# Gate projection in 512-column matmuls, output product split in three, and two moves in the token mixer

## What was changed

The gate chunks use two groups of 512 columns over the 1,024 real tokens, and leave out the meta tokens' columns. `w_out` is loaded in four parts during `merge` into spent rows of `cT`, rounded to fp32r by ScalarE; `route` forms its low part on VectorE, splits each tile of the mixed rows into a high and a low part, and makes the product as three fp32r products. `xn` of `route` lies in `cT` now. TensorE waits for `route`'s small loads only ahead of the first router product, and the last tile's transpose stands ahead of the ranks before it. In `mix`, the row maximum is taken over four heads before the first masked update and over the other four behind it, and the key norm of the next block stands behind the fourth masked update instead of the third.

```diff
 # project, TensorE
+            def chunk(n, u, spans):
...
+                for g, (at, width) in enumerate(spans):
+                    for k in range(KD):
+                        for a, b in ((wh, xh), (wl, xh), (wh, xl)):
+                            last = pe.matmul(ps[:, u, g, 0:width], a[:, u, k], b[:, k, at:at + width],
...
+            with pe.Fori(0, MIXED) as i:
                 for u in range(2):
...
+                    chunk(2 * i + u, u, [(g * GROUP, GROUP) for g in range(NGROUPS)])
+            with pe.Fori(MIXED, STEPS) as i:
+                for u in range(2):
+                    chunk(2 * i + u, u, [(META, SEQ // 2), (META + SEQ // 2, SEQ // 2)])
 # project, ScalarE
             def take_gate(n, u):
                 act.wait_ge(mm, n + 1)
-                act.activation(raw[:, u, 1:1 + TG].rearrange("p (g j) -> p g j", g=NGROUPS),
-                               ps[:, u, :, 0:GROUP], ACT.Tanh, scale=0.5).then_inc(ev, 1)
+                act.activation(raw[:, u, 1 + META:1 + T].rearrange("p (g j) -> p g j", g=2),
+                               ps[:, u, 0:2], ACT.Tanh, scale=0.5).then_inc(ev, 1)
 # mix, VectorE
                 if not first:
                     v.wait_ge(s["lgt"], HEADS * m + HEADS)
-                    link(v.tensor_reduce(mx, lg[:, :, :], AX.X, ALU.max))
-                    link(v.tensor_tensor(mx, mx, sink[:, :], ALU.max))
-                    link.add(v.tensor_scalar(nmx, mx, -1.0, None, ALU.mult))
-                    link(v.tensor_tensor(dsk, sink[:, :], mx, ALU.subtract))
-                    v.sem_inc(s["mx"], 1)
+                    link.add(v.tensor_reduce(mx[:, 0:4], lg[:, 0:4], AX.X, ALU.max))
...
+                    if l == 1 and not first:
+                        link(v.tensor_reduce(mx[:, 4:8], lg[:, 4:8], AX.X, ALU.max))
+                        link(v.tensor_tensor(mx, mx, sink[:, :], ALU.max))
+                        link.add(v.tensor_scalar(nmx, mx, -1.0, None, ALU.mult))
+                        link(v.tensor_tensor(dsk, sink[:, :], mx, ALU.subtract))
+                        v.sem_inc(s["mx"], 1)
...
-                    if l == 3 and prep:
+                    if l == (3 if first else 4) and prep:
                         key_norm(i + 1)
 # merge, SyncE
-            sp.dma_start(t["wout"][:, :, :], d["w_out"].rearrange("l (c p) n -> p (l c) n", p=P)).then_inc(t["wout_loaded"], 16)
+                if 3 <= j < 7:
+                    k = 2 * (j - 3)
+                    wo = d["w_out"].rearrange("l (c p) n -> p (l c) n", p=P)
+                    sp.wait_ge(al_done, 4 * K2)
+                    sp.dma_start(cT[:, source[k]:source[k] + 2, 0:D], wo[:, k:k + 2]).then_inc(t["wout_loaded"], 16)
 # merge, ScalarE
+                if j >= 4:
+                    act.wait_ge(t["wout_loaded"], 16 * (j - 3))
+                    for k in range(2 * (j - 4), 2 * (j - 3)):
+                        act.activation(t["wout"][:, k], cT[:, source[k], 0:D], ACT.Copy).then_inc(t["wout_high"], 1)
+            act.wait_ge(t["wout_high"], KD)
 # route, ScalarE
-                act.activation(ms[:, u], cT[:, CH_MIX:CH_MIX + KD, bass.ds(P + n * P, P)], ACT.Copy).then_inc(msr, 1)
+                act.activation(msh[:, u], cT[:, CH_MIX:CH_MIX + KD, bass.ds(P + n * P, P)], ACT.Copy).then_inc(msr, 1)
 # route, VectorE
+            def low(n, u):
+
+                v.wait_ge(msr, n + 1)
+                v.tensor_tensor(msl[:, u], cT[:, CH_MIX:CH_MIX + KD, bass.ds(P + n * P, P)], msh[:, u].bitcast(F32), ALU.subtract).then_inc(mlo, 1)
...
+            low(0, 0)
+            for k in range(KD):
+                v.tensor_tensor(woutl[:, k], cT[:, wout_raw[k], 0:D], wout[:, k].bitcast(F32), ALU.subtract).then_inc(wlo, 1)
+            low(1, 1)
+            v.wait_ge(ld, 8 * 16)
             link = Chain(v, own, 3)
+            v.wait_ge(wlo, KD)
             norm(0, 0, 0, link)
+            low(2, 0)
             norm(1, 1, 0, link)
...
+                    low(n + 2, (k + 1) % 2)
                     norm(n + 1, k, i + 1, link)
 # route, TensorE
-            pe.wait_ge(ld, 8 * 16)
-            pe.wait_ge(t["wout_loaded"], 16)
...
                     for k in range(KD):
-                        last = pe.matmul(ps_h[u][:, hf * 512:hf * 512 + 512], ms[:, u, k], wout[:, k, hf * 512:hf * 512 + 512],
-                                         start=(k == 0), stop=(k == KD - 1))
+                        pe.matmul(ps_h[u][:, c], msh[:, u, k], wout[:, k, c], start=(k == 0), stop=False)
+                    pe.wait_ge(mlo, n + 1)
+                    for k in range(KD):
+                        pe.matmul(ps_h[u][:, c], msl[:, u, k], wout[:, k, c], start=False, stop=False)
+                    for k in range(KD):
+                        if first:
+                            pe.wait_ge(wlo, k + 1)
+                        last = pe.matmul(ps_h[u][:, c], msh[:, u, k], woutl[:, k, c], start=False, stop=(k == KD - 1))
...
             product(1, 1)
+            pe.wait_ge(ld, 8 * 16)
             router(0)
...
+            turn(NB - 1, (NB - 1) % 2)
             ranks(NB - 2)
-            turn(NB - 1, (NB - 1) % 2)
             router(NB - 1)
             ranks(NB - 1)
```

More of the change, by code:

```diff
@@ L335, in _ @@
         def _(pe):
-            with pe.Fori(0, STEPS) as i:
-                for u in range(2):
[L338 to L348, removed]
+            def chunk(n, u, spans):
+                pe.wait_ge(wl_done, n + 1)
+                pe.wait_ge(ev, n + 1)
+                for g, (at, width) in enumerate(spans):
+                    for k in range(KD):
+                        for a, b in ((wh, xh), (wl, xh), (wh, xl)):
+                            last = pe.matmul(ps[:, u, g, 0:width], a[:, u, k], b[:, k, at:at + width],
+                                             start=(k == 0 and a is wh and b is xh), stop=(k == KD - 1 and b is xl))
+                last.then_inc(mm, 1)
+            with pe.Fori(0, MIXED) as i:
+                for u in range(2):
+                    chunk(2 * i + u, u, [(g * GROUP, GROUP) for g in range(NGROUPS)])
+            with pe.Fori(MIXED, STEPS) as i:
+                for u in range(2):
+                    chunk(2 * i + u, u, [(META, SEQ // 2), (META + SEQ // 2, SEQ // 2)])
         @block.scalar
@@ L1297, in route @@
 def route(nc, sems, t, d):
-    names = "r_ld r_x0 r_x1 r_ms r_mm r_h r_sq r_m r_sd r_xn r_st0 r_st1 r_tp r_xt r_lg r_e r_ex r_oh r_rk r_v r_to r_sc"
-    ld, x0, x1, msr, mm, hd, sqd, msd, sdd, xnd, st0, st1, tp, xt, lgd, eg, ex, oh, rk, own, to, sct = sems(*names.split())
+    names = "r_ld r_x0 r_x1 r_ms r_mm r_h r_sq r_m r_sd r_xn r_st0 r_st1 r_tp r_xt r_lg r_e r_ex r_oh r_rk r_ml r_wl r_v r_to r_sc"
+    ld, x0, x1, msr, mm, hd, sqd, msd, sdd, xnd, st0, st1, tp, xt, lgd, eg, ex, oh, rk, mlo, wlo, own, to, sct = sems(*names.split())
     NV = t["route_count"]
@@ L1306, in route @@
         wout = t["wout"]
+        wout_raw = [CH_Q + k for k in range(KD // 2)] + [CH_RR + k for k in range(KD // 2)]
         wr = sb("w_router", [P, KD, NG + E])
@@ L1310, in route @@
         iota, before, ones = sb("iota", [P, E]), sb("before", [P, P]), sb("ones", [P, P])
-        ms = sb("ms", [P, 2, KD, P])
+        woutl = sb("wout_low", [P, KD, D], F32R)
+        msh, msl = sb("msh", [P, 2, KD, P], F32R), sb("msl", [P, 2, KD, P], F32R)
         xb = sb("xb", [P, 2, D])
         h1 = sb("h1", [P, 2, D])
-        xn = sb("xn2", [P, NB, D])
+        xn = cT[:, 0:NB, 0:D]
         xdest = sb("xdest", [P, NB, TOPK], I32)
@@ L1407, in _ @@
             v.sem_inc(lgd, 1)
-            v.wait_ge(ld, 8 * 16)
+            def low(n, u):
+                v.wait_ge(msr, n + 1)
+                v.tensor_tensor(msl[:, u], cT[:, CH_MIX:CH_MIX + KD, bass.ds(P + n * P, P)], msh[:, u].bitcast(F32), ALU.subtract).then_inc(mlo, 1)
             def norm(n, u, pair, link):
@@ L1478, in _ @@
             base = 3 + link.n
-            with v.Fori(0, STEPS - 1) as i:
+            with v.Fori(0, STEPS - 2) as i:
                 link = Chain(v, own, i * NV + base)
@@ L1486, in _ @@
             assert link.n == NV, link.n
-            link = Chain(v, own, (STEPS - 1) * NV + base)
+            link = Chain(v, own, (STEPS - 2) * NV + base)
+            for k in range(2):
+                n = NB - 3 + k
+                if n + 2 < NB:
+                    low(n + 2, (k + 1) % 2)
+                norm(n + 1, k, STEPS - 1, link)
+                ranks(n - 1, link)
+                router(n, link)
             ranks(NB - 2, link)
@@ L1503, in _, with product @@
         def _(pe):
-            pe.wait_ge(ld, 8 * 16)
-            pe.wait_ge(t["wout_loaded"], 16)
             pe.wait_ge(own, 3)
-            def product(n, u, turned=True):
+            def product(n, u, turned=True, first=False):
                 pe.wait_ge(msr, n + 1)
@@ L1515, in product @@
                         turn(n - 1, (u + 1) % 2)
+                    c = slice(hf * 512, hf * 512 + 512)
                     for k in range(KD):
```

(13 more changed lines are left out.)

## The computation

```python
for l in range(DEPTH):
    xn = rmsnorm(h, norm_mix_g[l])
    cols = xn @ w_in[l]
    ...
    gate_c = cols[..., ATT_COLS + RWKV_COLS:]
    ...
    att_out = sliding_window_attention(q, k, v, attn_sinks[l]) @ w_o_attn[l]
    rwkv_out = rwkv7_time_mix(rwkv_c, shift_mu[l], w0[l], ...) @ w_o_rwkv[l]
    gates = jax.nn.sigmoid(gate_c.reshape(B, T, N_BRANCH, D_MODEL))
    merged = gates[:, :, 0] * att_out + gates[:, :, 1] * rwkv_out
    h = h + merged @ w_out[l]
    h = h + hierarchical_moe(rmsnorm(h, norm_ffn_g[l]), ...)
h = rmsnorm(h, norm_final_g)
return h[:, N_META:]
```

## Where the time went without the edit

| what | us |
|---|---|
| median of three runs (lowest, highest) | 1760.02 (1758.44, 1768.93) |
| the profiled execution | 1764.77 |
| its span in the profile | 1762.8 |
| PE busy | 1534.3 |
| DVE busy | 668.8 |
| ACT busy | 560.2 |

### Its profile

One profiled execution on the slowest core, in us unless ns is written; L12 is line 12 of the kernel. 1 busy time (PEld: TensorE's weight loads), 2 busy tenths in 40 slices (PEclk: granted clock), 3 DMA queues, 4 the chain that ended last, 5 costly groups with the idle time before them and its releaser, 6 DMA issues. The chain is left out here.

```text
span 1762.8 us, 29839 instructions
## 1 busy us (share of the span) xinstructions
PE 1534.3 (87%) x11358; PEld 1166.5 (66%) x11358; DVE 668.8 (38%) x1386; ACT 560.2 (32%) x1217; POOL 71.6 (4%) x94
## 2 busy tenths in 40 slices
PE   2899999999768888888888879979948999999966
PEld 2899999999657676676676667835534544455422
DVE  3433232111157466565655626414342111111116
ACT  6211111111144465465465452013311111111104
POOL 0000000000001100100110100000010000000011
PEclk9899999999877798888888889989968999999988
DMA  3311111222105045135236205523339999999955
GB/s 122 67 48 39 45 54 59 95 91 88 67 1 123 10 115 123 39 86 123 52 73 158 61 23 168 192 66 148 150 133 416 369 367 365 367 364 373 362 221 236
DMA packets 230948, 267.01 MB, mean 151 GB/s; under 512 B 147504, under 2 KB 193328, under 8 KB 217536
## 3 DMA queue, kind: packets, MB, share of 16 engines
q1 hardware_dynamic: 226240, 248.73, 42.8%
q0 software_dynamic: 4608, 16.78, 2.4%
HBM read 185.79 MB, written 79.69 MB: 151 GB/s over the span
## 5 line engine op out<-in xcount | busy, mean ns | idle before, releaser
L346 PE MATMUL proj_ps<-xh,wh 128*128 128x348 f32 x864 | 279.8, 324 | 7.9 <-DVE wl L395 7.9
L346 PE MATMUL proj_ps<-xh,wl 128*128 128x348 f32 x864 | 279.3, 323 | 0.0
L346 PE MATMUL proj_ps<-xl,wh 128*128 128x348 f32 x864 | 278.9, 323 | 0.0
L1719 PE MATMUL hh_ps<-w_gu,xT 128*128 128x512 f32 x512 | 228.4, 600 | 3.1 <-DMA w_gu<-in_e_up 3.1
L1719 PEld LDWEIGHTS hh_ps<-w_gu,xT 128*128 128x128 f32 x512 | 96.5, 193 | 112.5 <-issue 108.9
L346 PEld LDWEIGHTS proj_ps<-xh,wh 128*128 128x128 f32 x864 | 163.4, 189 | 8.2 <-DVE wl L395 8.2
L346 PEld LDWEIGHTS proj_ps<-xl,wh 128*128 128x128 f32 x864 | 163.7, 189 | 0.0
L346 PEld LDWEIGHTS proj_ps<-xh,wl 128*128 128x128 f32 x864 | 163.5, 189 | 0.0
L395 DVE TENSOR_TENSOR wl<-w_in_sb,wh 128x1024 fp32r<-128x1024 f32 x36 | 44.1, 1226 | 298.7 <-ACT wh L357 298.7
L1517 PE MATMUL h_ps<-wout,ms 128*128 128x512 f32 x256 | 114.4, 602 | 9.9 <-DMA aside<-in_c_aside 9.9
L1736 PE MATMUL y_ps<-w_dn,hT 128*128 128x512 f32 x256 | 115.3, 593 | 1.2 <-DVE y L1860 1.2
(11 more groups left out here) (315 smaller groups left out, 2416.2 us busy)
## 6 DMA issues: line engine op xcount, KB each, us to landing
w_gu<-in_e_gate SPq DMA_DIRECT2D x32, 1024.0 KB, 6.9
w_gu<-in_e_up SPq DMA_DIRECT2D x32, 1024.0 KB, 9.5
w_dn<-in_e_down SPq DMA_DIRECT2D x32, 1024.0 KB, 12.2
x_slots<-cT SPq DMA_DIRECT2D x48, 512.0 KB, 7.0
w_in_sb<-in_w_in SPq DMA_DIRECT2D x36, 512.0 KB, 3.9
xr<-x_slots SPq DMA_DIRECT2D x32, 512.0 KB, 13.3
y_rows<-y SPq DMA_DIRECT2D x32, 512.0 KB, 12.8
bias<-in_c_bias SPq DMA_DIRECT2D x8, 1088.0 KB, 5.8
```

Of the source, the lines that this page charges most:

```text
L346: last = pe.matmul(ps[:, u, g, 0:GROUP], a[:, u, k], b[:, k, cols], start=(k == 0 and a is wh and b is xh), stop=(k == KD - 1 and b is xl))
L1719: last = pe.matmul(ps_h[:, u % 2].rearrange("p a f -> p (a f)"), xT[:, u % 2, k], w[:, u, :, k], start=(k == 0), stop=(k == KD - 1))
```

## Measured

The kernel now needs 2.8% less time.

The changed kernel takes 1714.52 us (median of four runs, 1704.2 to 1717.13) against 1761.92 us before; the ratio is 0.972, with a 95% interval of 0.9698 to 0.9741. The profiled execution took 1716.27 us, its span 1714.3 us.

The account below looks back on a forecast made before the run. The prediction took TensorE as the bound of three of the touched stages, which run one after another. Savings of 6 + 20 + 4 + 3 + 12 = 45 us gave 1715 us, range 1698 to 1730.

Parts of the forecast that it names:

- Gates: Gate stretch: 48 matmuls of 512 columns (11.1 us) replace 72 of 348 (11.5 us) per chunk; sixteen chunks save about 6 us.
- Seven tiles of the output product: `route`: three-way split product takes 11.1 us a tile instead of 14.2, VectorE has room; seven tiles save about 20 us.
- Start of that stage: Start of `route`: the 9.7 us load wait mostly goes, but low parts feed the first product at VectorE's pace; 4 us saved.
- Tail: End of `route`: the transpose placed ahead of the ranks shortens the tail by about 3 us.
- Mixer: Mixer: fourth masked update about 1.3 us earlier without the key norm ahead, TensorE idles less; 10 to 15 us, say 12.
- Row maximum in halves: Mixer: VectorE has as much work before the second masked update as before; nothing gained.
- The rival that the prediction named: Output product: low-part waits drop TensorE to 1.2 GHz, adding some 50 us, about 1790 us; chance of slower 0.02.

## Review

### Why the prediction was right, and which step of it missed

Forecast were 1715 us, 45 us off, in a range of 1698 to 1730 us. Measured were 1714.5 us against 1761.9, and 1702.5 us in a later set of runs of the same kernel. The main cause of the measured outcome is the output product's stage, 25 us of the 48 in the profile (tiles 17.6, start 4.0, tail 3.3), above all its cheaper matmuls; the mixer gave 17 us (31 in the later profile), for the larger part by where TensorE's code lies, and the gates 6. The terms, one by one:

- **Gates: 6 us forecast, 5.7 measured.** Matmuls of 348 columns took 0.159 us each and those of 512 columns 0.231; 48 of the latter instead of 72 of the former make the chunk cheaper. That size had been read from `merge`, which ran the same kind of matmul in the kernel before.
- **Seven tiles of the output product: 20 us forecast, 17.6 measured.** An fp32r matmul of 512 columns costs little more than half of one of the two records of an f32 matmul: 48 of them at 0.23 to 0.24 us stand against 32 records at 0.44. With the product turned back into one f32 product and all else left as changed, the tiles took 115.8 us instead of 98.0, so the cheaper matmuls are shown to be the cause. VectorE's added pass fitted into its waits, as forecast: TensorE was busy all of the 98.0 us, VectorE 53.4.
- **Start of that stage: 4 us forecast, 4.0 measured.** The wait for loads fell from 9.7 to 3.5 us, and the low parts of the weight then held up the first product: TensorE's matmuls waited 2.4 us for them, and the granted clock was 0.81 in that stretch.
- **Tail: 3 us forecast, 3.3 measured**, with the last tile's transpose ahead of the ranks. No run took this one back alone.
- **Mixer: 12 us forecast, 17.2 measured; this is the step that missed, in its reason more than in its size.** The prediction put all of it down to the key norm, which had held up the fourth masked update, and had no term for the place of TensorE's code. Its own sum was loose as well: 1.3 us in each of seven blocks is 9 us, and the step to 12 was a guess that TensorE would idle less. The two moves in VectorE's order alone made the kernel 8 us faster, 1751.6 against 1759.9 us, and the mixer 13.4 us shorter in the profile; there the fourth update, counted from the block's second inverse table, came 2 to 3 us sooner. In the first profile of the changed kernel it came 17.3 to 22.2 us behind the table, where 19.7 to 19.8 had been usual, so that part of the mechanism did not show. And the 512-column gate chunks alone, which touch nothing in the mixer, took 28 us off it (590.3 to 562.0). What they change for it is the place of TensorE's code: its loop body in the mixer comes to lie some 200 instructions later. That this suffices is shown by the kernel before with 203 idle semaphore increments and nothing else, whose mixer went from 590.3 to 566.6 us. What changes is a stall of TensorE behind the jump to the next block, which the profile puts down to no other engine: 26.8 us in total before, 11.8 us in the changed kernel. With 53 idle increments added to the changed kernel the stretch around that jump, from a block's last write to the next block's second inverse table, was back at 14.4 to 14.9 us (14.9 to 15.4 before the change, 10.4 to 13.2 after it). Against this, a stall ahead of the first step of a pass of the inverse grew from 2.1 to 7.3 us.
- **Row maximum in halves: nothing gained, as forecast for the second update.** That update used to come 8.7 us behind the block's second inverse table; with the two moves alone it came 9.3 us behind it, so 0.6 us was lost there. In the changed kernel it was 9.3 to 11.5 us, with the grown stall in it. The two moves were only tried together, so the share of each is not settled.

The two causes in the mixer do not add. By the profiles, code place alone gave 23.7 and 28.3 us, and 21.5 us in the changed kernel without the moves; the moves alone gave 13.4; both together gave 17.2 and 30.8 us in two profiles of the changed kernel, and 38.2 in the one with the f32 product. These figures lean on one profile of the kernel before, a slower launch (1764.8 us, where the medians are 1759.9 to 1761.9). An estimate from the medians, with the other stages taken from the profiles and the rest given to the mixer, has 19 and 20 us for the place alone, 16 us in the changed kernel without the moves, 8 for the moves alone, 16 and 28 for both in the two sets, and 5 us for both with the code moved on by 53. In the first set, then, both together gave no more than the place alone had given.

The seven blocks of the changed kernel's loop took 56.5 to 67.5 us each, at granted clocks from 1.00 down to 0.77, where five of the same seven had taken 63.3 to 65.0 us before, at 0.87 to 0.92. Why the clock wanders more is open. The forecast of 45 us therefore held partly by luck: had the mixer run in the first set of runs as it did in the later one, 59 us would have gone.

The rival that the prediction named, a TensorE at 1.2 GHz in the output product because of the waits for low parts, did not come: the seven tiles ran at 14.0 us each and a granted clock of 1.00, and only the first product, at 0.81, was slower. Its price had also been added up wrongly: 384 matmuls at another 0.231 us each are 89 us, not 50, and neither leads from 1715 to the 1790 us that it gave.

On the stall the trace says this much. While TensorE stood idle behind the jump before the change, one packet of the instruction queue was moved; after the change two started just ahead of the idle stretch and none in it. The same holds at all six jumps between blocks in both kernels. Both rows are of DMA queues in short windows, first 731.5 to 736 us of the kernel before, then 715 to 717.9 us of the changed one (which has no such row for 717.9 to 719.8 us):

```profile
q8 instruction: 1, 0.02, 2.0%
```

```profile
q8 instruction: 2, 0.03, 6.3%
```

In the changed kernel's mixer the queue moved 70 packets, 1.15 MB, so 16.4 KB each. The Trainium skill, page "Runtime: NRT & Kernel Launch", section "Instruction fetch mechanics", has each engine's instruction buffer refilled in blocks of 16 KiB, 256 instructions, and says that a taken branch to a target outside the window forces a fetch before execution goes on. The trace agrees on the size of the packets and on a fetch in the stall; it does not name the engine that a packet was for, and that the fetch is what TensorE waits for is likely, not shown. That the place counts modulo 256 instructions rests on a single point, the changed kernel with 53 idle increments on top of its shift of about 203, in total about 256: the stretch around the jump was as long as before the change again, but in two stalls (21.1 us in twelve, at most 2.3 us each) where there had been one (26.8 us in six, up to 4.7).

### What to carry to other kernels

A change that adds or removes instructions in an engine ahead of a long loop can move that loop's time by 3 to 4% of its stage (about 20 of 590 us here); so compare the traces stage by stage, look at the rows of idle time put down to issue, and before crediting an edit in the loop, run the old kernel with idle instructions that put its loop in the new place. An f32 product of 512 columns is slower here than three fp32r products of split operands (0.44 us for each of two records against 0.23 us for each of three), which pays as long as the passes that make the low parts fit into another engine's waits. When two kernels differ by one stage, take the difference from that stage: here 18 us lost in `route` by an f32 product were invisible in the totals (1716.9 against 1714.5 us), because the mixer wandered by 21.

### What the runs showed that was not expected

- The same mixer code in the same place, in two profiles of the changed kernel and one with the f32 product, took 552.1, 559.5 and 573.1 us, at granted clocks of 0.87, 0.86 and 0.83, while the seven tiles of `route` took 98.0 us in all four profiles with the split product.
- `merge` took 89.3 to 89.7 us in all kernels with a changed mixer, code place or gates, save for the one with the f32 product (88.4), and 88.2 us before, also where nothing of its own was changed and no weight was loaded in it (89.7 us with the gate chunks alone). What costs the 1.3 us was not tried.
- A semaphore increment on TensorE is not free: 203 of them put its first transpose off by 12.4 us, 0.06 us each. Fifty-three at the same place put the first gate chunk off by nothing (297.6 us against 297.9).
- With the moves alone or with none of the change, one instruction packet starts inside each of the six stalls behind the jump; with the gate chunks or the 203 increments, none does.
